# Where the 24 blocks of modulation weights are loaded and multiplied in a two-layer trunk kernel

## The chip, the cores and the metric

The kernel runs on one core of one Trainium2 chip. Its time is the device time of one execution in microseconds, and a figure for a kernel is the median of several runs. Engines are named as in the profile: PE (matrix products), PEld (its weight loads), DVE (vector), ACT (scalar), POOL (GpSimd) and SP (sync). SP and POOL issue the DMAs.

## The reference

384 tokens of width 1024 (128 of context, 256 latent) pass two layers. In every layer `mod_w[l]` (1024 x 6144) turns two conditioning vectors (one for context, one for latents) into six rows of 1024 each, and these enter at four places:

```
m    = split(silu(cond) @ mod_w[l] + mod_b[l], 6)
h    = rms_norm(x, norm1_w[l]) * (1 + m[1]) + m[0]
x    = x + m[2] * mixer(h)
h2   = rms_norm(x, norm2_w[l]) * (1 + m[4]) + m[3]
x    = x + m[5] * moe(h2)
```

The mixer of layer 0 is a windowed attention with 8 heads beside a two-way gated recurrence (HGRN), with one input product of 3328 columns ahead of both. The mixer of layer 1 is a latent attention (compressed queries and keys, 16 heads). The mixture of experts has 32 experts of hidden width 256 in 4 groups; a token goes to the two best of its best group. All is in float32.

## The kernel before

**The stages in time.** Layer 0: four blocks of modulation weights, the input product in seven weight blocks with the levels of the recurrence's scan between them, six attention groups (a key head and a token tile each), the output product, routing, and 16 pairs of experts. Layer 1: compressed products, twelve attention groups, output product, routing, 16 pairs. Each engine has one program in this order. PE's results go round eight banks, whose order and draining engine are written out in `matmul_jobs`.

**Modulation.** `mod_w` is cut into 24 blocks of 512 columns (2 MB each); blocks 0 to 11 are layer 0's, 12 to 23 layer 1's, so of each twelve the pairs 0-1, 2-3, ... are the six rows above. SP loads a block (`load`, line 600) into one of three ring slots and then its bias (`load_bias`, line 610). PE's `modulation` (line 878) waits for the load, runs 64 products at line 888, and raises `slot_used`, for which SP's next load into that slot waits. DVE's `modulation` (line 2102) adds the bias and counts `modrow_ready`. For a shift or scale row a later step `turned` (PE line 866, DVE line 2082) transposes it into per-feature columns. A gate row (blocks 4, 5, 10, 11, 16, 17, 22, 23) is stored to `mod_dram` by POOL (`gate_rows`, line 714) and read back spread over all partitions into `GATE` (`spread_gate`, line 721).

**Where the blocks run.** Blocks 0 to 3 come first. Blocks 4 to 17 run inside the input product, two to a weight block (`mod_within`, `mod_behind`), all through ring slot 2, while the weight blocks go through slots 0 and 1. Block 18 runs after two tiles of the output product, and 19 to 23 in the routing (`assign`, PE line 1150; `route`, DVE line 1871): two ahead of the product for positions in the experts (`pos`), two ahead of the product that orders the pairs (`slot`, line 1168), one behind it. SP issues the loads of 19 to 23 (`late_modulations`, line 622) in its `pairs` (line 632), ahead of pair 2. Layer 1's own weights use the three slots in turn after that.

**The experts.** There are three sets of buffers for a pair's weights. SP issues pairs 0 and 1 when the mixer is done, pair 2 when all ring slots are free (the third set lies over the ring), and pair i from 3 on when pair i - 3 has been read; pair 3's first half needs only half of pair 0's gate and up product (`gu_half`; lines 647 and 650). POOL's `pairs` (line 739) gathers the tokens of a pair from `h2_dram` by an indirect DMA (line 749), one buffer ahead of PE, and scatters the results to `y_dram`. PE's `pairs` (line 1174) transposes the gathered tokens (line 1184), then runs gate, up and down products.

**Clearing.** `y_dram` of both layers (3 MB each) is set to zero by POOL with two DMAs from a tile `ZERO`, early in the input product; SP and POOL wait for `y_cleared`.

**Attention.** PE's `attention` (line 971) issues the scores of group n + 1, then `results(n)` (line 1036; layer 0 line 1049, layer 1 line 1056), which needs the probabilities that ACT and DVE made and turned. DVE and ACT have the same order of groups.

Of the kernel before, what the change touches and what calls it, by code (L numbers as in the profile page):

```python
# [4 lines left out]
P = 128  # L5
# [53 lines left out]
def turned_before(n):  # L59

    m = n - (1 if n < MOD_FIRST else 2)
    return m if m >= (0 if n < MOD_FIRST else MOD_FIRST) and n < MOD_LATE and not is_gate(m) else None


WIN_ORDER = (3, 4, 2, 0, 1, 5, 6)
MODS_PER_BLOCK = 2
TURNED_BY_SCALAR = (1, 2)
MOD_IN_ATTENTION = {}
MOD_LATE = 18
LEVELS_AFTER_GROUP = {2: (0, 1), 4: (2,), 5: (3,), 6: (4,), 8: (5,), 9: (6,), 10: (DIAG,)}  # L70
# [19 lines left out]
def matmul_jobs():  # L90
# [12 lines left out]
    def attention(layer):  # L103
# [76 lines left out]
    for layer in range(2):  # L180
        if layer == 0:
            for n, b in enumerate(WIN_ORDER):
                kind, block = ("qff", b - 2) if 2 <= b < 5 else ("qkv", b) if b < 2 else ("vg", b - 5)
                for i in range(GH if kind == "qff" else NT):
# [7 lines left out]
                    if mod_within(n, i) is not None:  # L192
                        modulation(mod_within(n, i))
# [24 lines left out]
        if layer == 0:  # L218
            late((), (18,))
# [21 lines left out]
def build(nc, I, O, mod_dram, h2_dram, *y_dram):  # L241
# [12 lines left out]
    with ExitStack() as ctx:  # L254
# [73 lines left out]
        ZERO = cut(22400, (D,))  # L328
# [269 lines left out]
        def _(sp):  # L598
            over = [None]

            def load(n):
# [5 lines left out]
                if key[0] == "mod" and key[1] <= MOD_LATE:  # L607
# [13 lines left out]

            def late_modulations():

                for m in (19, 20):
                    load(blockno[("mod", m)])
# [1899 lines left out]
```

## Time and profile before

| | us |
|---|---|
| runs, median (of 3) | 1157.47 |
| runs, lowest and highest | 1154.17, 1159.48 |
| profiled execution, span | 1161.8 |
| PE busy | 971.1 (84%) |
| DVE busy | 437.1 (38%) |
| ACT busy | 241.4 (21%) |
| POOL busy | 107.6 (9%) |

The profile is of one execution, whose span runs from its first to its last instruction. Busy time of an engine is the time in which one of its instructions ran. Times within the trace count from the span's start.

### The profile page before, as it was taken

The numbers are of one execution on the slowest core, as the hardware profiler recorded it, in microseconds if no ns is written. First come the engines' busy times: TensorE is split into PE (matmuls) and PEld (weight loads), VectorE is DVE, ScalarE is ACT, GpSimd is POOL, SyncE is SP. The second block draws the span as 40 slices with busy tenths as digits, with TensorE's granted clock in tenths as the row PEclk, the third lists the DMA queues.
The fourth block names the chain that finished last, engine by engine and source line by source line (L and its number), as shares of the span: only waits on it lengthen the run. The fifth ranks groups of instructions, "written<-read, shape, count | busy, mean of one in ns | idle before, by whom it ended". The sixth has DMA issues, their size and how long they took to land.

```text
span 1161.8 us, 15188 instructions
## 1 busy us (share of the span) xinstructions
PE 971.1 (84%) x6262; PEld 513.3 (44%) x6262; DVE 437.1 (38%) x942; ACT 241.4 (21%) x525; POOL 107.6 (9%) x131
## 2 busy tenths in 40 slices
PE   3779988879799799987878699999894799988785
PEld 3546556446546533333333364555444333333242
DVE  1432736367623423221221622545335233222135
ACT  2134232224212001000001312544212110000012
POOL 0500010000000111111112100000000111111100
PEclk8889999998998799999898899999997799999998
DMA  9996657560196799999999611003456499999992
GB/s 356 340 348 247 216 188 273 204 234 19 73 389 241 269 404 424 425 425 424 426 424 316 233 46 41 1 1 145 194 244 268 174 421 423 425 425 426 424 398 90
DMA packets 84744, 320.83 MB, mean 276 GB/s; under 512 B 10155, under 2 KB 13755, under 8 KB 60864
## 3 DMA queue, kind: packets, MB, share of 16 engines
q1 hardware_dynamic: 69200, 288.86, 62.2%
q0 software_dynamic: 13696, 26.14, 6.6%
q10 hardware_dynamic: 1776, 4.81, 1.0%
q8 instruction: 53, 0.87, 0.3%
q14 instruction: 19, 0.16, 0.0%
HBM read 312.95 MB, written 26.53 MB: 292 GB/s over the span
## 4 chain that ended last, share of the span: by engine, by line
PE 52%; DMA 27%; DVE 8%; SPq 6%; ACT 4%; issue 2%; DVEq 0%; ACTq 0%; PEldq 0%; POOLq 0%
PE bank L848 25%; DMA ARENA<-in_moe_w_up 19%; PE bank L1197 9%; DMA ARENA<-in_mod_w 7%; PE bank L888 4%; PE bank L1227 3%; SPq L647 3%; DMA ARENA<-h_dram,ARENA 1%; PE bank L1056 1%; SPq L650 1%; PE bank L1086 1%; ACT ARENA L1469 1%; PE bank L1184 1%; PE bank L1023 1%; PE bank L856 1%
## 5 line engine op out<-in xcount | busy, mean ns | idle before, releaser
L1197 PE MATMUL bank<-ARENA 128*64 128x512 f32 x960 | 227.9, 630 | 39.5 <-DMA ARENA<-in_moe_w_up 37.9
L848 PE MATMUL bank<-ARENA,hT 128*128 128x512 f32 (+3 forms) x480 | 189.7, 554 | 4.5 <-PE bank L888 2.0
L1197 PEld LDWEIGHTS bank<-ARENA 128*64 128x64 f32 x960 | 77.9, 145 | 186.5 <-issue 184.2
L848 PEld LDWEIGHTS bank<-ARENA,hT 128*128 128x128 f32 x480 | 92.4, 195 | 94.3 <-issue 81.5
L1227 PE MATMUL bank<-ARENA 128*64 128x512 f32 x512 | 116.9, 599 | 15.2 <-ACT ARENA L1537 15.2
L1981 DVE TENSOR_TENSOR ARENA<-bank,ARENA 128x256 f32<-128x256 f32 x32 | 13.6, 424 | 252.6 <-ACT ARENA L1527 243.8
L1527 ACT ACTIVATE ARENA<-bank 128x256 f32<-128x256 f32 x32 | 12.3, 385 | 381.6 <-PE bank L1197 352.9
L888 PE MATMUL bank<-ARENA,cond 128*32 128x128 f32 x1536 | 57.5, 313 | 37.3 <-DMA ARENA<-in_mod_w 36.6
L749 POOL DMA_INDIRECT ARENA<-h_dram,ARENA x32 | 36.6, 1143 | 548.8 <-DVE ARENA L1968 327.7
L1996 DVE SCALAR_TENSOR_TENSOR GATE<-bank,ARENA,GATE 128x512 f32<-128x512 f32 x60 | 42.3, 746 | 85.4 <-PE bank L1227 85.4
L848 PE MATMUL bank<-hT,ARENA 128*128 128x384 f32 x192 | 65.7, 502 | 6.6 <-DVE hT L2143 5.4
L888 PEld LDWEIGHTS bank<-ARENA,cond 128*32 128x32 f32 x1536 | 49.2, 126 | 45.1 <-DMA ARENA<-in_mod_w 27.1
L1227 PEld LDWEIGHTS bank<-ARENA 128*64 128x64 f32 x512 | 33.9, 137 | 76.1 <-issue 54.8
L848 PE MATMUL bank<-ARENA 128*128 128x384 f32 (+3 forms) x192 | 58.0, 532 | 2.6 <-DVE ARENA L2405 1.6
L848 PEld LDWEIGHTS bank<-hT,ARENA 128*128 128x128 f32 x192 | 37.1, 196 | 33.2 <-DVE hT L2143 5.6
L1184 PEld LDWEIGHTS bank<-ident,ARENA 128*128 128x128 f32 x256 | 32.2, 196 | 33.9 <-issue 22.7
L1184 PE MATMUL bank<-ident,ARENA 128*128 128x128 f32 x256 | 38.7, 297 | 9.0 <-DMA ARENA<-h_dram,ARENA 9.0
L1409 ACT ACTIVATE ARENA<-X 128x1024 f32<-128x1024 f32 x15 | 15.8, 1055 | 130.9 <-DVEq L1853 85.6
L848 PEld LDWEIGHTS bank<-ARENA 128*128 128x128 f32 (+1 forms) x192 | 28.8, 172 | 31.0 <-issue 17.4
L1985 DVE SCALAR_TENSOR_TENSOR GATE<-GATE,ARENA 128x1024 f32<-128x1024 f32 x32 | 40.8, 1275 | 0.0
L754 POOL DMA_INDIRECT y_dram<-GATE,ARENA x28 | 28.1, 1003 | 135.7 <-DVE GATE L1996 130.6
L1758 DVE TENSOR_REDUCE smallp<-bank 128x1 f32<-128x384 f32 (+2 forms) x68 | 32.6, 480 | 13.8 <-PE bank L1027 13.4
(313 smaller groups left out, 1011.3 us busy)
## 6 DMA issues: line engine op xcount, KB each, us to landing
ARENA<-in_moe_w_down SPq DMA_DIRECT2D x32, 2048.0 KB, 33.0
ARENA<-in_moe_w_gate SPq DMA_DIRECT2D x30, 2048.0 KB, 29.8
ARENA<-in_moe_w_up SPq DMA_DIRECT2D x30, 2048.0 KB, 34.3
ARENA<-in_mod_w SPq DMA_DIRECT2D x24, 2048.0 KB, 10.0
ARENA<-in_even_w_in SPq DMA_DIRECT2D x6, 2048.0 KB, 10.0
y_dram<-ARENA POOLq DMA_DIRECT2D x2, 3072.0 KB, 15.4
ARENA<-y_dram SPq DMA_DIRECT2D x6, 1024.0 KB, 18.2
GATE<-mod_dram POOLq DMA_DIRECT2D x8, 512.0 KB, 4.7
```

The lines of the kernel that those rows point to most:

```text
L647: sp.dma_start(gu[:, :, g, lo:hi], src[:, :, lo:hi]).then_inc(landed, 16)
L749: pool.indirect_dma_start(XG, None, h2_dram, bass.IndirectOffsetOnAxis(ap=IDX[:, i:i + 1], axis=0), bounds_check=TOK - 1, oob_is_err=False ...
L754: pool.indirect_dma_start(y_dram[layer].rearrange("j t d -> (j t) d"), bass.IndirectOffsetOnAxis(ap=PUT[:, i:i + 1], axis=0), YS, None, bo ...
L848: last = nc.tensor.matmul(out, lhs(c), rhs(c), start=(c == 0), stop=(c == chunks - 1))
L888: last = nc.tensor.matmul(out[32 * j:32 * j + 32, 0:P], cond[:, c, :], w[:, c, j * P:(j + 1) * P], start=(c == 0), stop=(c == DC - 1))
L1184: last = nc.tensor.transpose(banks[c // 4][:, (c % 4) * P:(c % 4 + 1) * P], XG[:, c::DC], ident[:])
L1197: last = nc.tensor.matmul(banks[2 + i % 2][64 * e:64 * e + 64, :], XGT[:, c, 64 * e:64 * e + 64], w[:, e, :, c, :], start=(c == 0), stop=( ...
L1227: last = nc.tensor.matmul(banks[5 + n][64 * e:64 * e + 64, :], ACTT[:, c, 64 * e:64 * e + 64], w[:, e, c, n * 512:(n + 1) * 512], start=(c ...
L1409: link(nc.scalar.activation(MIX[:, t, :], X[:, t, :], ACT.Square, scale=D ** -0.5, accum_out=small[:, t:t + 1]))
L1758: link(v.tensor_reduce(out=sp_[:, 16 + i:20:len(share)], in_=b[:, 0:len(hs) * nk].rearrange("p (h k) -> p h k", k=nk), axis=AX, op=ALU.max))
L1985: v.scalar_tensor_tensor(out=GS, in0=GATE[:, 1, 1, :], scalar=LATENT[:, i:i + 1], in1=GATE[:, 1, 0, :], op0=ALU.mult, op1=ALU.add).then_in ...
L1996: ins = v.scalar_tensor_tensor(out=y[:, cs], in0=banks[5 + n][:, :], scalar=SHARE[:, i:i + 1], in1=GS[:, cs], op0=ALU.mult, op1=ALU.mult)
```

## The change

Modulation is spread over the whole program. Before layer 0's attention there are now blocks 0 to 10, one behind each of the seven weight blocks. Blocks 11, 12 and 13 run after the results of groups 0, 1 and 2 of layer 0's attention, 14 and 15 in layer 0's routing (ahead of `pos` and of `slot`), 16 to 21 after the results of groups 0 to 5 of layer 1's attention, 22 and 23 in layer 1's routing. Blocks 4 to 15 pass ring slot 2, blocks 16 to 23 slot 0, for which the first of layer 1's query weights (`uq`, 0) is released after the first group of heads. SP loads block 15 (23 in layer 1) between pair 1 and pair 2, in place of `late_modulations`. Rows from 12 on take the places in the arena that those from 18 on had.

POOL clears `y_dram` of a layer inside that layer's attention (`clear_results`), from 512-wide zeros, and waits for it before its gathers. Its load of layer 1's router weights moves behind layer 1's other parameters. The gate rows 22 and 23 and their spreading stand round the first two gathers of layer 1. DVE waits for `y_cleared` before the first residual add, and two of its adds are linked by a semaphore.

```diff
 def turned_before(n):
 
     m = n - (1 if n < MOD_FIRST else 2)
-    return m if m >= (0 if n < MOD_FIRST else MOD_FIRST) and n < MOD_LATE and not is_gate(m) else None
+    return m if m >= (0 if n < MOD_FIRST else MOD_FIRST) and n not in (14, 15, 16, 17, 22, 23) and not is_gate(m) else None
 
 
 WIN_ORDER = (3, 4, 2, 0, 1, 5, 6)
-MODS_PER_BLOCK = 2
 TURNED_BY_SCALAR = (1, 2)
-MOD_IN_ATTENTION = {}
-MOD_LATE = 18
+MOD_LATE = 12
+IN_ROUTING = ((14, 15), (22, 23))
+MOD_AFTER = ({0: ((), (11,)), 1: ((), (12,)), 2: ((), (13,)), 4: ((12, 13), ())},
+             {0: ((), (16,)), 1: ((), (17,)), 2: ((), (18,)), 3: ((), (19,)), 4: ((), (20,)), 5: ((), (21,)), 7: ((20, 21), ())})
 LEVELS_AFTER_GROUP = {2: (0, 1), 4: (2,), 5: (3,), 6: (4,), 8: (5,), 9: (6,), 10: (DIAG,)}
 
 
-def mod_within(n, i):
-
-    return MOD_FIRST + MODS_PER_BLOCK * n if i == (1 if n < 3 else 0) else None
-
-
 def mod_behind(n):
 
-    return MOD_FIRST + MODS_PER_BLOCK * n + 1
+    return MOD_FIRST + n
 
 
...
-        ZERO = cut(22400, (D,))
+        ZERO = [MIX[:, 0, 0:512], cut(22240, (512,))]
...
         for n in range(nwin):
-            mod_block(MOD_FIRST + MODS_PER_BLOCK * n)
             mod_block(mod_behind(n))
             big_block(n + 2)
-        for m in range(MOD_LATE, MODS):
-            mod_block(m, (2, 2, 1, 0, 2, 1)[m - MOD_LATE])
-        layer1 = [(("dkv",), rows(I["mla_w_dkv"][0], DC), (DC, KVR + RD)),
-                  (("dq",), rows(I["mla_w_dq"][0], DC), (DC, QR)),
-                  (("ukv",), rows(I["mla_w_ukv"][0], 2), (2, 2048))]
+        for m in range(mod_behind(nwin), 16):
+            mod_block(m)
+        add_block(("dkv",), rows(I["mla_w_dkv"][0], DC), (DC, KVR + RD), 0)
+        add_block(("dq",), rows(I["mla_w_dq"][0], DC), (DC, QR), 1)
+        add_block(("ukv",), rows(I["mla_w_ukv"][0], 2), (2, 2048), 2)
         for n in range(2):
-            layer1.append((("uq", n), rows(I["mla_w_uq"][0], 3)[:, :, n * 768:n * 768 + 768], (3, 768)))
+            add_block(("uq", n), rows(I["mla_w_uq"][0], 3)[:, :, n * 768:n * 768 + 768], (3, 768), n)
+        for m in range(16, 22):
+            mod_block(m, 0)
         for n in range(2):
-            layer1.append((("wout", 1, n), wout[1][:, :, n * 512:n * 512 + 512], (DC, 512)))
-        for n, (key, src, shape) in enumerate(layer1):
-            add_block(key, src, shape, n % RING)
+            add_block(("wout", 1, n), wout[1][:, :, n * 512:n * 512 + 512], (DC, 512), 2 - n)
+        for m in range(22, MODS):
+            mod_block(m, 0)
...
-                if key[0] == "mod" and key[1] <= MOD_LATE:
+                if key[0] == "mod":
...
                 sp.wait_ge(mixer_done, layer + 1)
-                sp.wait_ge(y_cleared, 32)
+                if layer:
+                    sp.wait_ge(y_cleared, 32)
                 for i in range(PAIRS):
-                    if i == SETS - 1 and layer == 0:
-                        late_modulations()
+                    if i == SETS - 1:
+                        load(blockno[("mod", IN_ROUTING[layer][1])])
                     if i == SETS - 1:
...
-            for n in range(blockno[("mod", MOD_LATE)] + 1):
+            for n in range(blockno[("mod", IN_ROUTING[0][1])]):
...
-            for n in range(first1 + RING, len(blocks)):
+            for n in range(first1 + RING, blockno[("mod", 23)]):
                 load(n)
             pairs(1)
...
+            def clear_results(layer):
+
+                pool.wait_ge(zero_made, layer + 1)
+                dma(y_dram[layer].rearrange("j t d -> (j t) d").rearrange("(p r) (h d) -> p (r h) d", p=P, h=2),
+                    ZERO[layer].unsqueeze(1).to_broadcast([P, 4 * NT, 512]), y_cleared)
...
+                pool.wait_ge(y_cleared, 16 * (layer + 1))
...
                 gather(0)
-                if layer == 0:
+                if layer == 1:
                     gate_rows(22)
                     gate_rows(23)
                 gather(1)
+                if layer == 1:
+                    spread_gate(1, 1)
...
-            pool.wait_ge(zero_made, 1)
-            for layer in range(2):
-                dma(y_dram[layer].rearrange("j (t p) d -> p (j t) d", p=P), ZERO.unsqueeze(1).to_broadcast([P, 2 * NT, D]), y_cleared)
             gate_rows(4)
             gate_rows(5)
             spread_gate(0, 0)
-
-            gate_rows(10)
-            gate_rows(11)
-            spread_gate(0, 1)
             emptied_now(pool, ("qkv", 1, 0))
             dma(O[2][0, 0].rearrange("s h d -> s (h d)"), QKVt[:, 0, 512:640], stored)
             dma(O[3][0, 0].rearrange("s h d -> s (h d)"), QKVt[:, 0, 640:768], stored)
-            gate_rows(16)
-            gate_rows(17)
+            gate_rows(10)
             pool.wait_ge(out_ready, 1)
             dma(ST[:, 0, :].rearrange("p (h e) -> p h e", h=GH), I["state_hgrn"][0, 0, 0].rearrange("h k v -> k h v"), l1params_in)
             dma(ST[:, 1, :].rearrange("p (h e) -> p h e", h=GH), I["state_hgrn"][0, 0, 1].rearrange("h k v -> k h v"), l1params_in)
+            clear_results(0)
+            gate_rows(11)
+            spread_gate(0, 1)
...
 
-            router(1)
-            pool.wait_ge(placed, NT)
-            spread_gate(1, 0)
             pool.wait_ge(experts_over, 1)
...
-            spread_gate(1, 1)
             pool.wait_ge(out_ready, 4)
             dma(O[5][0, 0], CQ[:, 0, QR:QR + KVR], stored)
             dma(O[6][0, 0], CQ[:, 0, QR + KVR:], stored)
+            router(1)
+            clear_results(1)
+            gate_rows(16)
+            gate_rows(17)
+            pool.wait_ge(placed, NT)
+            spread_gate(1, 0)
 
             pairs(1)
...
                     contract(bank(("qT1", g, 3))[:, 0:2 * P], lambda c: WROT[:, c, rot], lambda c: CQT[:, c, P:TOK], 3)\
                         .then_inc(bank_filled, 1)
+                    if g == 0:
+                        used(("qT1", g, 1), ("uq", 0))
                     if g == 3:
-                        for block in (("ukv",), ("uq", 0), ("uq", 1)):
+                        for block in (("ukv",), ("uq", 1)):
...
-                    if layer == 0 and n in MOD_IN_ATTENTION:
-                        modulation(MOD_IN_ATTENTION[n])
-
+                    late(*MOD_AFTER[layer].get(n, ((), ())))
...
             def assign(layer):
 
-                if layer == 0:
-                    late((18,), (19, 20))
+                modulation(IN_ROUTING[layer][0])
...
-                if layer == 0:
-                    late((19, 20), (21, 22))
+                modulation(IN_ROUTING[layer][1])
...
                 if layer == 0:
-                    late((21,), (23,))
-                emptied_now(pe, ("mod", 23) if layer == 0 else ("slot", layer))
+                    late(IN_ROUTING[0], ())
+                emptied_now(pe, ("modT", 15) if layer == 0 else ("slot", layer))
```

On DVE the calls of `modulation` and `late` follow the same places.

## Rows read from the trace of the kernel before

**Rows 1.** The page's head.

```profile
span 1161.8 us, 15188 instructions
```

**Rows 2.** Stretches: bounds, length, busy by engine (PE, PEld, DVE, ACT, POOL), clock, DMA share, GB/s.

```profile
42.00:248.60 206.60, 184.11 (x2009) 110.36 (x2009) 91.02 (x127) 60.30 (x60) 18.69 (x30) 0.96 0.68 243
248.60:312.60 64.00, 49.70 (x325) 37.02 (x326) 48.97 (x121) 26.83 (x84) 4.18 (x6) 0.89 0.20 76
666.00:827.40 161.40, 149.80 (x838) 92.48 (x839) 67.63 (x227) 60.40 (x164) 1.09 (x2) 0.95 0.13 44
915.10:1127.00 211.90, 185.77 (x886) 74.03 (x882) 56.92 (x81) 18.86 (x45) 29.92 (x29) 0.98 1.01 416
```

**Rows 3.** Modulation products, 42 to 249 us: group (busy, mean ns, idle before); one block.

```profile
L888 PE MATMUL bank<-ARENA,cond 128*32 128x128 f32 x896 | 30.7, 295 | 17.4 <-DMA ARENA<-in_mod_w 17.0 <-PE bank L848 0.3
...
54.86 1.95 PE L888 MATMUL bank<-ARENA,cond 128*32 128x128 f32 x64
```

**Rows 4.** Loads of `mod_w`: one issue (KB, us to landing); all 24.

```profile
ARENA<-in_mod_w SPq DMA_DIRECT2D x1, 2048.0 KB, 8.7
...
DMA to landing us min/median/max: 8.4/10.0/16.9
```

**Rows 5.** PE in order of time (start, length): layer 0's first three attention results.

```profile
270.16 1.12 PE L1049 MATMUL bank<-ARENA 128*64 128x256 f32 x4
...
275.69 1.52 PE L1049 MATMUL bank<-ARENA 128*64 128x256 f32 x12
...
283.04 1.52 PE L1049 MATMUL bank<-ARENA 128*64 128x256 f32 x12
```

**Rows 6.** Order of time in layer 0's routing, PE and POOL; brackets: idle before.

```profile
375.10 3.26 PE L888 MATMUL bank<-ARENA,cond 128*32 128x128 f32 x64
...
387.41 3.07 PE L888 MATMUL bank<-ARENA,cond 128*32 128x128 f32 x64 [2.25 <-DMA ARENA<-in_mod_w]
...
395.68 1.09 POOL L749 DMA_INDIRECT ARENA<-h_dram,ARENA  x1 [112.50 <-DVE ARENA L1968]
...
399.14 1.97 PE L1184 MATMUL bank<-ident,ARENA 128*128 128x128 f32 x8 [2.26 <-DMA ARENA<-h_dram,ARENA]
```

**Rows 7.** SP's issues for pairs 2 and 3 (both layers); layer 1's slot product.

```profile
397.99 0.48 SPq L650 DMA_DIRECT2D ARENA<-in_moe_w_down  x1
...
407.19 0.37 SPq L647 DMA_DIRECT2D ARENA<-in_moe_w_gate  x1
...
869.80 0.37 SPq L647 DMA_DIRECT2D ARENA<-in_moe_w_gate  x1
...
897.95 2.77 PE L1168 MATMUL bank<-ARENA,GATE 128*128 128x32 f32 x12 [6.04 <-DVE ARENA L1954]
...
915.09 0.37 SPq L647 DMA_DIRECT2D ARENA<-in_moe_w_gate  x1
```

**Rows 8.** DMA issues, layer 0: pair 2's last part, POOL's second gather.

```profile
ARENA<-in_moe_w_down SPq DMA_DIRECT2D x1, 2048.0 KB, 18.3
...
ARENA<-h_dram,ARENA POOLq DMA_INDIRECT x1, 9.7
```

**Rows 9.** The chain that ended last, in order of time: last expert load per layer.

```profile
583.69 44.17 DMA ARENA<-in_moe_w_up
...
1091.36 35.63 DMA ARENA<-in_moe_w_up
```

**Rows 10.** PE in order of time: layer 1's attention results of five groups.

```profile
744.22 0.66 PE L1056 MATMUL bank<-ARENA 128*64 128x128 f32 x8
...
749.90 2.83 PE L1056 MATMUL bank<-ARENA 128*64 128x128 f32 x24 [0.53 <-ACT ARENA L1516]
...
767.69 1.53 PE L1056 MATMUL bank<-ARENA 128*64 128x128 f32 x24
...
772.09 0.66 PE L1056 MATMUL bank<-ARENA 128*64 128x128 f32 x8
...
777.09 2.77 PE L1056 MATMUL bank<-ARENA 128*64 128x128 f32 x24 [0.53 <-ACT ARENA L1516]
```

More of the change, by code:

```diff
@@ L217, in matmul_jobs @@
         project(layer, 1)
-        if layer == 0:
-            late((), (18,))
         to_features("h2T", layer, 0)
@@ L620, in load_bias @@
                     sp.dma_start(bias_of(m)[g:g + 97:32, :], bias).then_inc(modbias_in[m % 2], 16)
-            def late_modulations():
-                for m in (19, 20):
-                    load(blockno[("mod", m)])
-                    load_bias(m)
-                for m in (21, 22, 23):
-                    load(blockno[("mod", m)])
-                for m in (21, 22, 23):
-                    load_bias(m)
             def pairs(layer):
@@ L1059, in results @@
                     last.then_inc(bank_filled, 1)
-                    if layer == 0 and n in MOD_IN_ATTENTION:
-                        modulation(MOD_IN_ATTENTION[n])
+                    late(*MOD_AFTER[layer].get(n, ((), ())))
                 if layer == 1:
@@ L1134, in project_and_route @@
                 project(layer, 1)
-                if layer == 0:
-                    late((), (18,))
                 normalised(layer, 0)
@@ L1150, in assign @@
             def assign(layer):
-                if layer == 0:
-                    late((18,), (19, 20))
+                modulation(IN_ROUTING[layer][0])
                 new_input()
@@ L1162, in assign @@
                     .then_inc(bank_filled, 1)
-                if layer == 0:
-                    late((19, 20), (21, 22))
+                modulation(IN_ROUTING[layer][1])
                 new_input()
@@ L1170, in assign @@
                 if layer == 0:
-                    late((21,), (23,))
-                emptied_now(pe, ("mod", 23) if layer == 0 else ("slot", layer))
+                    late(IN_ROUTING[0], ())
+                emptied_now(pe, ("modT", 15) if layer == 0 else ("slot", layer))
             def pairs(layer):
@@ L1315, in _ @@
                                     near_level(levels[0])
-                                if mod_within(nth, t) is not None:
-                                    modulation(mod_within(nth, t))
                         else:
@@ L1323, in _ @@
                                     .then_inc(bank_filled, 1)
-                                if mod_within(nth, h) is not None:
-                                    modulation(mod_within(nth, h))
                             used(key, ("win", b))
@@ L1784, in modulations @@
                 def modulations(n):
-                    if layer == 0 and n in MOD_IN_ATTENTION:
-                        modulation(MOD_IN_ATTENTION[n])
+                    late(*MOD_AFTER[layer].get(n, ((), ())))
                 if layer == 1:
@@ L1925, in route @@
                 feed(v.tensor_tensor(SEL[:, NT + 2, :], SEL[:, NT + 1, :], SEL[:, 2, :], ALU.add))
-                if layer == 0:
-                    late((18,), (19, 20))
+                modulation(IN_ROUTING[layer][0])
                 b = filled(dve, ("pos", layer))
@@ L1954, in route @@
                 feed(v.tensor_tensor(pairs_of, pairs_of, LOHI[:, 5, :].unsqueeze(2).to_broadcast([P, 2 * NT, PAIRS]), ALU.mult))
-                if layer == 0:
-                    late((19, 20), (21, 22))
+                modulation(IN_ROUTING[layer][1])
                 b = filled(dve, ("slot", layer))
@@ L1971, in route @@
                 if layer == 0:
-                    late((21,), (23,))
+                    late(IN_ROUTING[0], ())
             def pairs(layer):
@@ L2145, in _ @@
             feed(ins)
+            v.memset(ZERO[0], 0.0).then_inc(zero_made, 1)
             dve.wait_ge(lb_in, 32)
@@ L2362, in _ @@
                 else:
+                    v.memset(ZERO[1], 0.0).then_inc(zero_made, 1)
                     def squares(b, lo, n):
@@ L2420, in _ @@
                         emptied_by_me(v.tensor_copy(hT[:, 4:8, t * P:(t + 1) * P], b[:, :].rearrange("p (c n) -> p c n", c=4)))
+                if layer == 0:
+                    dve.wait_ge(y_cleared, 16)
                 residual(layer, 0)
@@ L2423, in _ @@
                 residual(layer, 1)
-                if layer == 0:
-                    late((), (18,))
                 dve.wait_ge(modc_ready, 2 * layer + 2)
```

27 lines of the change are left out of this document (8 added, 19 removed).

## The prediction

> **What bounds the kernel now.** I read the page first, then the busy time by stage, then the order of time on TensorE, SP and POOL. The page shows a span of 1161.8 us [rows 1]; the three timed runs have a median of 1157.47. The profiled execution's own time is known only as this span, 4.3 us above the median, so I work out a difference against the span and set it off the median. By stage [rows 2]: in the input projection (42 to 248.6 us) PE is busy 184 of 206.6 us; in layer 0's attention 49.7 of 64.0, with a softmax chain on DVE and ACT in the gaps; in layer 1's mixer 149.8 of 161.4 with DMA at 0.13; in the experts the DMA is full (1.01 at 416 GB/s). So the blocks of `mod_w` go from a stage where they cost TensorE time and waits into one where the DMA idles but TensorE doesn't.
>
> In the experts one event matters: pair 3's first load (it needs half of pair 0's gate and up product) starts the saturated stream. In layer 1 it is issued at 915.09 [rows 7] and the last `moe_w_up` lands at 1091.36 + 35.63 = 1126.99 [rows 9]: 211.9 us. In layer 0: 407.19 to 583.69 + 44.17 = 627.86: 220.7. The difference of 8.8 us is pair 2. In layer 0 it is issued only at 397.99, once block 23 is read, and its last part lands 18.3 us later [rows 7, 8], 9.1 after pair 3's issue. In layer 1 it was issued at 869.80 and is long there.
>
> **1. Input projection: seven blocks fewer.** Fourteen blocks cost 30.7 us of PE, and PE waited 17.0 us for their loads [rows 3]. The reason is the one slot: a block's load starts when the one before is consumed, takes 8.7 us [rows 4], and the next is wanted half a weight block later: on average (206.6 - 30.7 - 17.0) / 14 = 11.3 us, less in the short blocks and where a load takes long. With one block per weight block, 22.7 us apart, every load has landed. A warm block is 1.95 us [rows 3], against a present mean of 30.7 / 14 = 2.19. So 7 x 1.95 = 13.7 remain of 30.7 (-17.0), the waits go (-17.0), and so do, by my estimate, seven hand-overs between products (-1.7) and some transposes of their rows (-1). Against it I put +1 where PE, now faster, gets ahead of ACT's exponentials. Sum **-36** (bounds: -20 if the DVE and ACT chain gives back nearly all waits, -38 if nothing holds). The two clears of `y_dram` (6 MB around 50 us) leave this stage too; one block beside them took 16.9 us to land [rows 4], a wait counted above.
>
> **2. Layer 0's attention: blocks 11, 12, 13 between groups.** Each costs 1.95 us plus about 0.2. Block 11 is there. Group results end at 271.3, 277.2 and 284.5 [rows 5]. In that clock: block 11 runs until 273.5; block 12's load is issued then and lands at 282.3, but PE is ready at 277.2 + 2.2 = 279.4: a wait of 3. DVE stands in the same place (it waits for the block's bank ahead of its drains of the turned probabilities), so the softmax chain waits as well. Block 12 ends at 284.3, block 13 lands at 293.1, and results 2 end about 290.8: a wait of 2.3. It ends at 295, where 284.5 stood: +10.5, of which DVE, which ran ahead with maxima, gives back 1; two transposes cost 0.6. **+10** (bounds: +3 if the present 14 us of PE gaps take the blocks, +15). The 3 MB clear that POOL now issues here, and the gate rows behind it on its queue, are done before DVE asks (block 12 needs row 10 stored); DMA is at 0.20 [rows 2].
>
> **3. Layer 0's routing.** Block 18 goes: -2.2. Blocks 19 to 23 become 14 and 15 with the pattern kept: the first ran at 375.10, the next one's load was issued after it, landed at 387.41 and its product took 3.07 [rows 6]. Block 15 does the same behind SP's wait for block 14, so PE reaches the slot product when it did; DVE has two rows less ahead of its codes: -1. SP issues pair 2 after block 15, at about 390.5 instead of 397. That ends the backlog: **-8.8**. But it is now in flight when POOL's first gather starts at 395.68. That gather took 3.4 us to the first transpose at 399.14 [rows 6]; the second one, beside pair 2, took 9.7 [rows 8]. I take 9, so +5.5 (bounds 0 and +6.5) until pair 3. Sum **-6.5**.
>
> **4. Layer 1's attention: blocks 16 to 21.** PE has 11.6 us free in the whole mixer [rows 2], so the blocks add themselves: 6 x 2.15 = 12.9, four transposes 1.2. All six share slot 0, so each load starts when the last block is consumed and takes 0.15 + 8.6 us. Between group results there are in turn 752.7 - 744.9, 769.2 - 752.7, 772.8 - 769.2 and 779.9 - 772.8 us [rows 10], that is 7.8, 16.5, 3.6 and 7.1, up to the results in front of blocks 17 to 20. Against 8.75 of load: block 17 waits about 1.0, 18 not, 19 waits 5.3 (and then runs slow, +1.1, as the block at 387.41 did), 20 about 1.5, and 21 stands as 18 does, since the pattern repeats by threes. Sum of waits 8.9; present waits of PE there that vanish -1.5: 21.5. **+22** (bounds: +11 if the waits hide, +30 with loads of 10 to 11 us). SP issues the output weights behind block 21's load, some 30 us before they are needed. POOL's router weights, second clear and gate rows stand before pair work only.
>
> **5. Layer 1's routing: blocks 22, 23.** Block 22 has landed long before. Block 23's load is issued when PE has consumed 22, about 886 (378.4, the end of the first block in layer 0's routing [rows 6], plus the 507.9 us between the layers' pair 3 issues), and lands about 895; with a cold product it ends at 897 to 898.5, and the slot product started at 897.95 [rows 7]: no delay, at most 1. Pair 2 moves from 869.80 to about 898 and again meets the first gather: +5.5 (bounds 0 and +6.5). The warmer PE shortens the slot product of 2.77 by up to 0.9. POOL's new load of `GATE` stands behind gather 1; DVE needs it at the end of pair 0's first product, about when it lands: +0.5. **+5.5**.
>
> Sum: -36 + 10 - 6.5 + 22 + 5.5 = **-5.0 us**, so 1152.5 us. What a measurement of this kernel can tell from no change is about 0.5%, 5.8 us: the forecast lies just inside it.
>
> On the size of the waits in 2 and 4: of 24 block loads the fastest landed in 8.4 us, the median in 10.0 [rows 4]. The Trainium skill ("DMA: Bandwidth & Descriptors", Anatomy of one DMA) fits a transfer, for the GpSimd path, as about 2.0 us plus its bytes over 436 GB/s; for 2 MB that would be 6.8 us, an estimate from the page, and no load here comes near it; by it the sum would be about -13.
>
> **The rivals.**
> *A, the blocks hide better:* attention's waits shrink, because loads land sooner or because the groups spread apart under the softmax chain. With loads of 6.8, five waits (3.0, 2.3, 1.0, 5.3, 1.5) lose up to 1.9 each, 8.2, and the slow clock after the longest goes, 1.1: some -9.5 more, 1143. For it: the 14 of 64 us in layer 0's attention in which PE stands idle; against it the minimum of 8.4.
> *B, gathers aren't slowed:* if the engines alternate between POOL's queue and SP's, half a megabyte at half of 416 GB/s costs 2.5 us instead of 1.2, so +1.3 per layer instead of 5.5: 1144. Against it: the 9.7 us. The Trainium skill says (same page, Queues, rings and completion order) that each DMA engine goes round its rows of queues by packets; that is this mechanism, and the trace's 9.7 speaks against so small a price.
> *C, slower:* the loads in slots 2 and 0 land late, since POOL's clears, stores and state loads now fall into the attentions. Each us above 8.7 lengthens five waits; at 10.9 us the gain of 5.0 plus 5.8 is gone (5 x 2.2 = 11), and at 13, which the load beside another has shown (16.9 the longest [rows 4]), it is 5 x 4.3 = 21 more: 1174; at 11.5, 1166. For it: the median of 10.0; against it DMA shares of 0.20 and 0.13.
> *D, the projection doesn't get as short as its PE work:* the DVE and ACT chain holds it, -20 instead of -36: 1168. Against it: the chain's work is 91 and 60 us in 206 [rows 2]. This is the case in which the change doesn't do what it says.
>
> **Numbers.** Main case 0.50, with its own range 1147 to 1159 (0.17 of it below 1151.7, the limit of "faster"); A 0.16; B 0.10; C 0.15 (0.10 beyond 1163.3); D 0.09 (0.05 beyond). Faster 0.43, same 0.42, slower 0.15. The range has to reach A and B and leave out most of C and D: 1141 to 1165.
>
> **What would show it.** Step 1: no wait of `mod_w` product for its load after 60 us, and the transposes of queries begin near 212 instead of 248.6. Step 2: waits for DMA ahead of blocks 12 and 13, mixer's end near 286. Step 3: pair 3's issue to last `moe_w_up` about 212 in layer 0 too, first gather 8 to 10 us. Step 4: one wait of about 5 us at block 19, the mixer some 183 us long. Step 5: pair 2 issued near the slot product, gather slow again. The forecast is wrong if the projection stays above 180 us, if the first gathers stay under 5, or if the loads in attention take over 11.

## The result, and the profile after

The changed kernel takes 1164.64 us (median of 7 runs, 1158.66 to 1168.35), the kernel before 1155.55 (7 runs, 1152.90 to 1159.48): a ratio of 1.007, 95% interval 1.0046 to 1.0095. It is slower by about 8 us; the forecast was 5 us faster, 1152.5. The time lies inside the range given (1141 to 1165), but the sign is wrong, and the forecast gave 0.15 to "slower".

The profile says less than the runs. The head of the page and the group of modulation products:

```profile
span 1160.2 us, 15186 instructions
...
L875 PE MATMUL bank<-ARENA,cond 128*32 128x128 f32 x1536 | 61.1, 326 | 40.5 <-DMA ARENA<-in_mod_w 39.6
```

All 24 blocks take 61.1 us of PE (57.5 before), with 39.6 us of waits for their loads ahead of them. But the span is 1.6 us *shorter* than in [rows 1], and the program's own time for this execution is 1162.03, 1.8 more than its span. By the same 1.8 the profiled execution of before, which the sum was made against, took 1163.6, 8 us above the median of the runs of before. So one profile of each can't show the result; four of before and two of the changed kernel (all the profiles that the runs below gave) come nearer. I cut the span at events that both kernels have: the query transposes, SP's first load of pair 0 and of pair 3, layer 1's first product. The changed kernel's cuts, in order of time on PE and SP (pair 2's loads are the ones at 367.25 and 892.43):

```profile
217.72 1.50 PE L1312 MATMUL bank<-ident,ARENA 128*128 128x128 f32 x12 [0.33 <-PE bank L875]
...
295.13 0.37 SPq L627 DMA_DIRECT2D ARENA<-in_moe_w_gate  x1
...
367.25 0.37 SPq L627 DMA_DIRECT2D ARENA<-in_moe_w_gate  x1
...
388.52 0.37 SPq L627 DMA_DIRECT2D ARENA<-in_moe_w_gate  x1
...
632.08 14.04 PE L835 MATMUL bank<-ARENA,hT 128*128 128x288 f32 x48 [1.76 <-DVE hT L1721]
...
819.58 0.37 SPq L627 DMA_DIRECT2D ARENA<-in_moe_w_gate  x1
...
892.43 0.37 SPq L627 DMA_DIRECT2D ARENA<-in_moe_w_gate  x1
...
913.94 0.37 SPq L627 DMA_DIRECT2D ARENA<-in_moe_w_gate  x1
```

| stretch | before, four profiles | mean | changed, two profiles | mean | change | forecast |
|---|---|---|---|---|---|---|
| projection, from 42 us | 206.6, 207.7, 204.7, 204.9 | 206.0 | 175.7, 174.8 | 175.2 | -30.7 | -36 |
| layer 0's attention, to pair 0's load | 64.1, 64.1, 65.2, 64.1 | 64.4 | 77.4, 80.7 | 79.1 | +14.7 | +10 |
| output product and routing, to pair 3's load | 94.5, 93.6, 93.9, 100.2 | 95.6 | 93.4, 93.6 | 93.5 | -2.1 | +2.3 |
| layer 0's experts, to layer 1's first product | 259.3, 260.1, 256.7, 250.6 | 256.7 | 243.6, 243.4 | 243.5 | -13.2 | -8.8 |
| layer 1's mixer, to pair 0's load | 160.9, 160.1, 160.3, 160.5 | 160.5 | 187.5, 188.6 | 188.0 | +27.6 | +22 |
| layer 1's output product and routing | 87.7, 87.6, 87.6, 87.6 | 87.6 | 94.4, 93.3 | 93.8 | +6.2 | +5.5 |
| rest | 246.7, 246.6, 246.8, 247.0 | 246.8 | 246.3, 246.7 | 246.5 | -0.3 | 0 |
| sum | | | | | +2.2 | -5.0 |

(The forecast for layer 0's routing is split here into -2.2, -1 and +5.5 ahead of pair 3's load, and -8.8 behind it.) The signs are all as forecast but one, yet the three stages in which PE does the work of the blocks each came out about 5 us worse: 5.3 + 4.7 + 5.6 = 15.6. Experts and routing gave 8 back.

The first row starts at a fixed time, not at an event. The input product itself begins at 42.02 and 42.16 us in the first two profiles of before, at 40.37 and 40.70 in the other two, at 40.71 and 39.74 in the changed kernel's. The first and the third of before:

```profile
42.02 12.91 PE L848 MATMUL bank<-hT,ARENA 128*128 128x384 f32 x32 [5.40 <-DVE hT L2143]
```

```profile
40.37 13.00 PE L848 MATMUL bank<-hT,ARENA 128*128 128x384 f32 x32 [5.34 <-DVE hT L2143]
```

From there to the query transposes it is 206.2 to 207.5 us in the four of before and 177.0 in both of the changed kernel: -29.6. The other 1.1 us of the row lie ahead of the projection.

Stretches of the changed kernel, with busy times and the clock, against [rows 2]: projection, layer 0's attention, layer 1's mixer.

```profile
42.00:217.70 175.70, 166.42 (x1554) 95.62 (x1553) 88.33 (x113) 60.08 (x60) 11.25 (x18) 0.97 0.46 159
217.70:295.10 77.40, 57.95 (x520) 44.13 (x521) 50.47 (x128) 27.39 (x84) 7.59 (x11) 0.85 0.55 200
632.10:819.60 187.50, 163.39 (x1226) 104.54 (x1227) 70.25 (x238) 60.40 (x164) 10.99 (x16) 0.92 0.40 138
```

In the projection PE is busy 166.4 of 175.7 us. In layer 0's attention the granted clock is 0.85 (0.89 before), in layer 1's mixer 0.92 (0.95): PE there is slower, and not only busier. The blocks in the attention stages, in order of time on PE (the bracket is idle time before, and what ended it), layer 0's 12 and 13 and layer 1's 16 to 20 with the results behind block 16:

```profile
251.72 3.64 PE L875 MATMUL bank<-ARENA,cond 128*32 128x128 f32 x64 [3.85 <-DMA ARENA<-in_mod_w]
...
264.93 1.96 PE L875 MATMUL bank<-ARENA,cond 128*32 128x128 f32 x64 [1.47 <-DMA ARENA<-in_mod_w]
```

```profile
710.16 1.96 PE L875 MATMUL bank<-ARENA,cond 128*32 128x128 f32 x64
...
715.26 1.53 PE L1045 MATMUL bank<-ARENA 128*64 128x128 f32 x24 [0.23 <-ACT ARENA L1495]
...
721.04 2.98 PE L875 MATMUL bank<-ARENA,cond 128*32 128x128 f32 x64 [4.25 <-DMA ARENA<-in_mod_w]
...
740.92 1.95 PE L875 MATMUL bank<-ARENA,cond 128*32 128x128 f32 x64
...
751.54 3.64 PE L875 MATMUL bank<-ARENA,cond 128*32 128x128 f32 x64 [4.77 <-DMA ARENA<-in_mod_w]
...
764.01 3.64 PE L875 MATMUL bank<-ARENA,cond 128*32 128x128 f32 x64 [4.00 <-DMA ARENA<-in_mod_w]
```

Five of these blocks wait for their load, 5.3 us in layer 0 and 13.0 in layer 1, and where the wait was near 4 us the block takes 2.98 to 3.64 us instead of 1.95. The loads were hardly late; all 24:

```profile
DMA to landing us min/median/max: 8.4/9.3/16.4
```

The fastest took 8.4 us as before, the median 9.3 instead of 10.0 [rows 4]; those that PE waited for in the attentions took 8.5 to 9.4, in the other profile 8.6 to 11.0. The fit of the Trainium skill that the prediction weighed ("DMA: Bandwidth & Descriptors", Anatomy of one DMA), 6.8 us as an estimate, has again no load here that agrees with it.

### The profile page after: what moved, and what is told of

Same layout as the page of the kernel before. It is cut to its first block, busy times and chain, and to the rows that moved or that the text cites. A ratio compares the mean times of both kernels' runs of the same rounds, so it can differ in the third digit from the quotient of the medians.

```text
span 1160.2 us, 15186 instructions
## 1 busy us (share of the span) xinstructions
PE 965.1 (83%) x6262; PEld 510.4 (44%) x6262; DVE 437.7 (38%) x943; ACT 241.9 (21%) x525; POOL 107.4 (9%) x131
## 4 chain that ended last, share of the span: by engine, by line
PE 59%; DMA 22%; DVE 8%; SPq 5%; ACT 4%; issue 2%; DVEq 0%; ACTq 0%; PEldq 0%; POOLq 0%
PE bank L835 27%; DMA ARENA<-in_moe_w_up 12%; PE bank L1180 12%; DMA ARENA<-in_mod_w 5%; PE bank L1210 5%; PE bank L875 4%; SPq L627 3%; DMA ARENA<-in_moe_w_down 3%; PE bank L1167 2%; DMA ARENA<-h_dram,ARENA 1%; PE bank L1073 1%; PE bank L1045 1%; PE bank L1012 1%; SPq L630 1%; DVE X L2009 1%
## 5 line engine op out<-in xcount | busy, mean ns | idle before, releaser
L875 PE MATMUL bank<-ARENA,cond 128*32 128x128 f32 x1536 | 61.1, 326 | 40.5 <-DMA ARENA<-in_mod_w 39.6
L1506 ACT ACTIVATE ARENA<-bank 128x256 f32<-128x256 f32 x32 | 12.3, 385 | 370.3 <-PE bank L1180 348.7
L875 PEld LDWEIGHTS bank<-ARENA,cond 128*32 128x32 f32 x1536 | 52.1, 132 | 47.5 <-DMA ARENA<-in_mod_w 29.4
L835 PE MATMUL bank<-hT,ARENA 128*128 128x384 f32 x192 | 65.2, 502 | 6.2 <-DVE hT L2118 5.5
L835 PEld LDWEIGHTS bank<-hT,ARENA 128*128 128x128 f32 x192 | 37.5, 197 | 32.8 <-DVE hT L2118 5.7
L1388 ACT ACTIVATE ARENA<-X 128x1024 f32<-128x1024 f32 x15 | 15.8, 1055 | 125.8 <-DVEq L1831 83.0
```

Source lines behind the costliest of these rows:

```text
L835: last = nc.tensor.matmul(out, lhs(c), rhs(c), start=(c == 0), stop=(c == chunks - 1))
L875: last = nc.tensor.matmul(out[32 * j:32 * j + 32, 0:P], cond[:, c, :], w[:, c, j * P:(j + 1) * P], start=(c == 0), stop=(c == DC - 1))
L1388: link(nc.scalar.activation(MIX[:, t, :], X[:, t, :], ACT.Square, scale=D ** -0.5, accum_out=small[:, t:t + 1]))
```

## The experiments

Ratios are to the kernel before, run beside them, with 95% intervals. Stretches are those of the table above.

**A second profile of before.** No edit.

> The kernel before, unchanged, for a second profile. Theory 1 (the first profile of before was a long execution, its excess of some 6 to 8 us in the input projection, where two waits for blocks of mod_w of 6.4 and 4.9 us were each followed by a product in 3.64 us): the ratio is 1.000, the span is 1151 to 1156, and the projection from 42 us to the query transposes is 198 to 203 us instead of 206.6, without a wait over 4 us. Theory 2 (the first profile was typical stage by stage, and the change loses time that its own profile does not show): the projection takes 205 to 208 us again.

Ratio 0.9995 (0.9971 to 1.002); the span is 1161.8 again, the projection 207.7, with 15.8 us of waits for `mod_w`. Theory 1 falls for the projection: the waits that the change removes are there each time, 15.8 to 17.0 us in the four profiles of before. This execution too is a long one, 1163.6 us where the median of its runs is 1158.8.

**One part alone: the clears.** In the kernel before, the early clear of `y_dram` is replaced by the changed kernel's `clear_results` in each attention.

```diff
-            for layer in range(2):
-                dma(y_dram[layer]..., ZERO..., y_cleared)
...
             dma(ST[:, 1, :]..., l1params_in)
+            clear_results(0)
...
             dma(O[6][0, 0], CQ[:, 0, QR + KVR:], stored)
+            clear_results(1)
```

> The kernel before with one part of the change alone: y_dram is cleared inside each layer's attention. If the two clears delay loads of mod_w in a typical execution: 4 to 9 us faster than before. If they collide only in some executions, or in the first profile alone: within 2 us of before, with a smaller spread between runs.

Ratio 0.9939 (0.9913 to 0.9966), 7 us faster: this part of the change is a gain. The projection takes 198.6 us instead of 206.0, layer 0's attention 64.1 as before, so the 3 MB cost nothing there. Then, in order of time on SP and PE, pair 2's first load, the first transpose of gathered tokens, pair 3's load:

```profile
387.16 0.38 SPq L647 DMA_DIRECT2D ARENA<-in_moe_w_gate  x1
...
396.01 1.97 PE L1191 MATMUL bank<-ident,ARENA 128*128 128x128 f32 x8 [9.04 <-DMA ARENA<-h_dram,ARENA]
...
404.97 0.37 SPq L647 DMA_DIRECT2D ARENA<-in_moe_w_gate  x1
```

Pair 2's load now stands ahead of the gather, issued at 387.66, whose landing took 8.3 us; and layer 0's experts take 250.5 us, where the mean of before is 256.7. That is the trade of step 3 in another kernel.

**The changed kernel's two routing blocks, both ahead of the position product.** The second one's load goes to ring slot 1, free since the output product.

```diff
-        for m in range(mod_behind(nwin), 16):
-            mod_block(m)
+        mod_block(11); ...; mod_block(14)
+        mod_block(15, 1)
...
-            mod_block(m, 0)
+        mod_block(22, 0)
+        mod_block(23, 1)
...
                 modulation(IN_ROUTING[layer][0])
+                modulation(IN_ROUTING[layer][1])
                 new_input()
                 out = bank(("pos", layer))
```

> The changed kernel, with the second block of each routing loaded into a slot of the output weights and multiplied ahead of the position product, so that pair 2 is issued some 8 us earlier. Theory (the first gather waits in the DMA engines beside pair 2): the first gathers take 3.5 to 6 us instead of 8.1 and 8.5 to landing, pair 3 is issued 4 to 7 us earlier per layer, 8 to 14 us faster than the changed kernel, so at or a little below the kernel before. Rival (the gather is slow for another reason, or the start of pair 3 is held elsewhere): under 3 us.

Ratio 1.0005 (0.9978 to 1.0032), so some 5 to 8 us better than the changed kernel's two ratios, less than expected. The gathers land in 4.2 and 5.1 us, as the theory says. In layer 1 pair 3's load comes 2.9 us earlier; in layer 0 not at all (94.2 us against 93.5). In order of time on PE, the last router product and the first transpose:

```profile
351.86 3.60 PE L836 MATMUL bank<-WR,hT 128*128 128x36 f32 x16 [1.51 <-ACT hT L1404]
...
380.53 1.97 PE L1168 MATMUL bank<-ident,ARENA 128*128 128x128 f32 x8 [6.05 <-DMA ARENA<-h_dram,ARENA]
```

The router's product took 3.60 us, where the same product of the changed kernel took 1.98, and the gather was issued at 376.31, 80.8 us behind pair 0's load instead of 76.4. What the gather gained was given back ahead of it: in part as clock, and in part because the second block's product now stands ahead of the position products, which begin 68.5 us behind pair 0's load instead of 64.7, while PE waits 6.05 us ahead of the slot product, where block 15 runs in the changed kernel.

**Cut loads in the changed kernel's attentions.** One of a block's eight chunks is loaded.

```diff
+                if key[0] == "mod" and key[1] in (12, 13, 16, 17, 18, 19, 20, 21):
+                    view, src = view[:, 0:1, :], src[:, 0:1, :]
```

> The changed kernel with the loads of blocks 12, 13 and 16 to 21 cut to an eighth (their rows are then wrong); the products are all there. If TensorE's waits for these loads are on the path: the waits of 5.3 us in layer 0's attention and 13.0 in layer 1's go, and the slow products behind them (four of 3.0 to 3.64 us), together 18 to 25 us faster than the changed kernel. Rival (the softmax chain would hold PE anyway): under 10 us.

Ratio 0.982 (0.9786 to 0.9853), 1135.6 us: 27 to 29 us less than the changed kernel by its two ratios, above the 18 to 25 expected. Layer 0's attention takes 67.7 us instead of 79.1, layer 1's mixer 167.7 instead of 188.0. The two stretches with busy times and the clock:

```profile
216.40:284.20 67.80, 53.70 (x520) 41.03 (x521) 50.22 (x128) 27.13 (x84) 7.58 (x11) 0.90 0.47 175
626.90:794.60 167.70, 156.54 (x1226) 98.81 (x1227) 70.23 (x238) 60.14 (x164) 10.98 (x16) 0.98 0.27 89
```

PE has the same 520 and 1226 products as in the changed kernel. Against the changed kernel's first profile, 18.3 us of visible waits go and 29.5 us are saved; the other 11.1 us are PE busy for less time, at a granted clock of 0.90 and 0.98 instead of 0.85 and 0.92. Against its second profile it is 21.5 us of waits, 33.8 saved and 12.3 of busy time. And the products alone, nine of them in two stages, cost 3.3 + 7.2 us where PE's work on them is 17.6.

**The blocks after every second group.** Nothing is left out here.

```diff
-MOD_AFTER = ({0: ((), (11,)), 1: ((), (12,)), 2: ((), (13,)), 4: ((12, 13), ())},
-             {0: ((), (16,)), 1: ((), (17,)), ..., 5: ((), (21,)), 7: ((20, 21), ())})
+MOD_AFTER = ({0: ((), (11,)), 2: ((), (12,)), 4: ((), (13,)), 5: ((12, 13), ())},
+             {0: ((), (16,)), 2: ((), (17,)), ..., 10: ((), (21,)), 11: ((20, 21), ())})
```

(Block 21's load is issued behind those of layer 1's output weights.)

> The changed kernel with the attention blocks after every second group instead of every one: 12 and 13 after groups 2 and 4, 17 to 21 after groups 2, 4, 6, 8, 10. Theory 1 (the loss is TensorE waiting for a load that has one group's time, and running slow behind the wait): two groups take more than the 8.7 us of a load, the waits go, and it is 18 to 28 us faster than the changed kernel, 1.0 to 1.7% faster than before. Theory 2 (the cut loads of the earlier run gained by moving fewer bytes or by less contention, not by the waits): under 8 us faster than the changed kernel.

Ratio 0.9868 (0.9837 to 0.9898), 1141.6 us: 21 to 23 us faster than the changed kernel run beside it, and faster than before. Theory 2 falls, since all bytes are loaded. Blocks 17 to 21 in order of time on PE:

```profile
723.10 1.95 PE L875 MATMUL bank<-ARENA,cond 128*32 128x128 f32 x64
...
734.76 1.96 PE L875 MATMUL bank<-ARENA,cond 128*32 128x128 f32 x64
...
757.37 1.96 PE L875 MATMUL bank<-ARENA,cond 128*32 128x128 f32 x64
...
769.62 1.96 PE L875 MATMUL bank<-ARENA,cond 128*32 128x128 f32 x64 [0.36 <-DMA ARENA<-in_mod_w]
...
785.23 3.64 PE L875 MATMUL bank<-ARENA,cond 128*32 128x128 f32 x64 [2.60 <-DMA ARENA<-in_mod_w]
```

Three have no wait, one 0.36 us; only block 21, whose load stands behind the output weights' and took 13.5 us to land, waits 2.60 and then takes 3.64. Layer 0's attention takes 67.7 us, layer 1's mixer 172.4.

**Both edits together.**

> The same, and both blocks of each routing ahead of the position product with their loads in two slots. If the two edits act in different stages, it is a further 3 to 8 us faster than with the attention edit alone; if the slow clock behind the routing's gaps takes the gain of the shorter gathers, within 3 us of it.

Ratio 0.9785 (0.9751 to 0.9818), 1132.2 us: 9.4 less than with the attention edit alone, a little above the 3 to 8 expected. The stretch from pair 0's to pair 3's load is 91.8 us in layer 0 (98.1 with the attention edit alone) and 91.4 in layer 1 (92.5): here the gain stayed.

**Cut loads in the kernel before's projection.** The same cut for blocks 4 to 17.

> The kernel before with the loads of blocks 4 to 17 cut to an eighth (rows then wrong). This prices the waits in the projection. If they cost what the profile of before shows (15.8 to 17.0 us of waits, two or three products at 3.64 us): 18 to 24 us faster than before. If the vector and scalar chain takes back a part of them, as it would in the changed kernel: 8 to 14 us.

Ratio 0.9812 (0.9779 to 0.9844), 22 us. The projection's stretch:

```profile
42.00:227.30 185.30, 179.64 (x2008) 107.06 (x2008) 90.60 (x126) 59.95 (x60) 17.42 (x28) 0.99 0.39 134
```

It is 20.7 us shorter than the mean, with a clock of 0.99; PE's busy time falls by 4.5 from [rows 2]. So the 16 to 17 us of waits were worth their length and some clock on top; the vector and scalar chain took nothing back.

**The changed kernel again.** No edit.

> The changed kernel, unchanged, on the chip of the other runs: ratio 1.004 to 1.010 to the kernel before. A second profile: the waits for loads in layer 1's attention 11 to 15 us, in layer 0's 4 to 7, the projection to the query transposes 174 to 178 us.

Ratio 1.0051 (1.0023 to 1.0078); waits for loads of 14.0 us in layer 1's mixer and 7.5 in layer 0's attention (the upper bound given was 7), the projection 174.8.

**Two more profiles of before.** No edit.

> The kernel before, one more profile. Both profiles of it so far have a span of 1161.8, some 5 us above what the median of its runs leaves. If an execution nearer the median is shorter in the projection (under 204 us, by fewer us of waits or by the clock), the excess that the forecast counted as a saving lies there. If the projection is 206 to 208 again while the span is shorter, the excess lies elsewhere and the saving was real.

> The same once more, for the spread of the stages from one execution to another.

Spans 1157.1 and 1157.0, 4.7 us shorter. The query transposes come 2 to 3 us earlier, but most of that is gained ahead of the input product, which begins 1.6 us earlier; from its start the projection takes 206.3 and 206.2 us, against 206.6 and 207.5. By the expectation's second case the saving counted there was real. The rest lies in layer 0's routing and experts together (350.6 and 350.8 us against 353.8 and 353.7). In the second of them SP issued pair 2's first load 0.45 us after POOL began its gather, at 393.64; in the other three it is 1.4 to 2.0 us:

```profile
394.09 0.38 SPq L647 DMA_DIRECT2D ARENA<-in_moe_w_gate  x1
...
402.13 1.97 PE L1184 MATMUL bank<-ident,ARENA 128*128 128x128 f32 x8 [8.23 <-DMA ARENA<-h_dram,ARENA]
...
411.20 0.37 SPq L647 DMA_DIRECT2D ARENA<-in_moe_w_gate  x1
```

The gather then takes 8.4 us to land (3.3 to 3.5 in the other three), pair 3 comes at 100.2 us instead of 93.9 behind pair 0, and the experts take 250.6 instead of 256.7. The two amounts almost cancel.

**An earlier row in the projection.** On top of both edits DVE takes block 8's row ahead of level 5's exponents.

```diff
-                    exponents(5)
                     modulation(mod_behind(4))
+                    exponents(5)
```

> The version with both edits, and DVE adds the row of block 8 ahead of level 5's exponents instead of behind them. Theory (in the projection TensorE waits 3.7 us for a bank that this row add empties, and runs at half clock for some us behind that wait): the wait goes, the projection to the query transposes is 168 to 172 us instead of 174 to 176, 3 to 8 us faster than without this edit. Rival (the later exponents make TensorE wait at level 4 or 5): within 2 us.

Ratio 0.9797 (0.9769 to 0.9826), 1130.4 us, which is not to be told from 0.9785. In the profile the projection falls from 176.4 to 171.4 us, though the wait is only shortened from 3.74 to 2.63:

```profile
160.16 8.57 PE L837 MATMUL bank<-ARENA,hT 128*128 128x512 f32 x16 [2.63 <-issue]
```

That the edit is worth something is not shown. Of the 5 us, 2.7 are there before block 8 starts (at 155.58 instead of 158.29), which the edit can't touch; 1.1 are the shorter wait, and 1.2 the product behind it, 8.57 us for 9.78, which varies by more without the edit (below).

## Why the prediction was wrong

**Step 1, the projection: -36, measured -30.** The waits and the seven blocks went as written; the cut loads put waits and slow blocks together at 20.7 us, where the sum had 17.0 and, in the block mean of 2.19 us, 14 x 0.24 = 3.4. What failed is the +1 for PE getting ahead of the other engines. PE in order of time, block 8 and the product behind it:

```profile
157.39 1.95 PE L875 MATMUL bank<-ARENA,cond 128*32 128x128 f32 x64
...
163.09 9.97 PE L835 MATMUL bank<-ARENA,hT 128*128 128x512 f32 x16 [3.74 <-DVEq L2090]
```

The product needs a bank that DVE empties when it adds the block's row, and DVE stands in four passes of level 5's exponents: 3.74 us, in each profile of the changed kernel. With 1.5 more at level 2 that is 5.2 where I put 1. I had argued for ACT and never listed what DVE does ahead of a row add. This is rival D's mechanism at a third of its size. Behind the wait the clock falls, in this profile but not in each (the clock is the third figure from the end); first the changed kernel, then the one with blocks after every second group, which has the same projection:

```profile
152.00:162.00 10.00, 7.04 (x199) 5.84 (x187) 9.92 (x13) 3.40 (x3) 0.00 (x0) 1.00 0.51 173
162.00:172.00 10.00, 8.91 (x14) 3.85 (x15) 1.99 (x3) 0.00 (x0) 0.00 (x0) 0.66 0.66 251
```

```profile
152.00:162.00 10.00, 5.96 (x172) 4.52 (x172) 9.77 (x13) 3.15 (x2) 0.00 (x0) 1.00 0.71 251
162.00:172.00 10.00, 10.00 (x118) 4.72 (x117) 0.61 (x1) 3.25 (x2) 0.00 (x0) 1.00 0.49 174
```

At 0.66 the product takes 9.97 us, at 1.00 it took 7.13: 2.8 us more that the step didn't have, beside the 4.2 of waits. (The query transposes come 5.0 us apart in these two profiles; the other 2.2 us lie ahead of block 8, which starts at 157.39 and at 155.24.)

**Step 2, layer 0's attention: +10, measured +15.** The waits were forecast at 3.0 and 2.3 and were 3.9 and 1.5, in the other profile 3.5 and 4.0. What the step left out is that the product behind such a wait runs at 3.3 to 3.6 us, and that the transposes behind it are slow too. I priced that once, for block 19, though [rows 6] show 3.07 us behind a wait of 2.25.

**Step 4, layer 1's mixer: +22, measured +28, with the worst wrong term in it.** The waits were put at 1.0, 0, 5.3 and 1.5 and came as 4.25, 0, 4.77 and 4.00. I took the time between two groups' results from [rows 10] as it stood and let the load run against all of it. Block 16 ended at 712.12 and results 1 at 716.79: 4.7 us, where I had 7.8. Two things went off. The results of 749.90 were slow in that profile, 2.83 us for 1.53. And ahead of them PE had run its scores in small groups with waits for ACT between them, from 746.64 to 749.38:

```profile
746.64 0.99 PE L1023 MATMUL bank<-ARENA 64*128 64x128 f32 x4
...
747.80 0.48 PE L1023 MATMUL bank<-ARENA 64*128 64x128 f32 x2 [0.17 <-ACT ARENA L1469]
```

In the changed kernel the softmax chain goes on while PE multiplies block 16, and the same scores run from 713.88 to 715.03, without a wait:

```profile
713.88 0.71 PE L1012 MATMUL bank<-ARENA 64*128 64x128 f32 x8
```

Block 20 likewise had 4.6 us where I had 7.1. Block 19 had 3.9 where I had 3.6: between those two results PE had waited for nobody in the profile of before, and nothing went off. So three of five loads, of 8.5 to 8.7 us, landed 4 to 5 us after PE wanted them. On the other hand I let the blocks add all of their 12.9 us of PE work; with the waits gone, by cut loads, they and their transposes add 7.2. The waits with the slow products behind them cost 188.0 - 167.7 = 20.3 us, where the sum had 8.9: that is the term that failed most.

**Steps 3 and 5 held in their mechanism.** The gathers beside pair 2, from 371.54 and 896.34 on, landed after 8.1 and 8.5 us, and PE waited:

```profile
379.68 1.97 PE L1167 MATMUL bank<-ident,ARENA 128*128 128x128 f32 x8 [10.20 <-DMA ARENA<-h_dram,ARENA]
...
904.87 1.97 PE L1167 MATMUL bank<-ident,ARENA 128*128 128x128 f32 x8 [10.75 <-DMA ARENA<-h_dram,ARENA]
```

Rival B is out. The Trainium skill's rule that each DMA engine goes round the queues that have work by packets ("DMA: Bandwidth & Descriptors", Queues, rings and completion order) doesn't let one expect that half a megabyte waits so long; no run here shows at what point in the engines it waits. Ahead of pair 3, layer 0's routing got 2.1 us shorter, where I had 2.3 longer. One of the four profiles of before has the slow gather itself; against the other three the change is -0.5: 6.5 us less up to the gather, where I had 3.2, and 6.0 more from there on, where I had 5.5. Behind pair 3's load the experts gained 13.2, not 8.8. Up to the last `moe_w_up` landed it is 8.9 (219.5 us in the mean of before, 210.7 and 210.6 in the changed kernel), as forecast. The other 4 lie after that load: to layer 1's first product it is 37.2 us in the mean of the four profiles of before, and 632.08 - 599.25 = 32.8 in both of the changed kernel's. Products of the last experts there in the first profile of before, in the kernel with the clears moved, and in the changed kernel:

```profile
627.90 6.58 PE L1207 MATMUL bank<-ARENA 128*64 128x256 f32 x32 [3.45 <-DMA ARENA<-in_moe_w_up]
...
642.76 2.46 PE L1248 MATMUL bank<-GATE,ARENA 128*128 128x512 f32 x4 [2.70 <-issue]
```

```profile
621.81 3.67 PE L1214 MATMUL bank<-ARENA 128*64 128x256 f32 x32 [1.19 <-DMA ARENA<-in_moe_w_up]
...
633.65 1.95 PE L1255 MATMUL bank<-GATE,ARENA 128*128 128x512 f32 x4 [2.59 <-issue]
```

```profile
598.91 4.05 PE L1190 MATMUL bank<-ARENA 128*64 128x256 f32 x36
...
610.21 1.95 PE L1231 MATMUL bank<-GATE,ARENA 128*128 128x512 f32 x4 [1.67 <-DVE ARENA L1972]
```

In the four of before PE is busy 24.0 to 26.9 us of this stretch at a granted clock of 0.81 to 0.87, in the changed kernel 22.4 us at 0.91: some 3 of the 4 us are slow products, behind a wait for the last load of 3.45 us in the first profile, which the changed kernel doesn't have. The changed kernel also no longer spreads gate rows here (POOL's queue moved 2.7 MB before, 0.7 MB now), a move that I had costed at nothing. But that can be 1 us at most of it: the kernel with the clears moved spreads the same rows here (2.5 MB) and takes 33.7 us. Its wait ahead of the product with `GATE` is 2.59 us, as before, instead of 1.67; that the rows cause this wait is argued, not tried.

**The rivals.** C named the right side and nearly the right time, 1166, but not the mechanism: the loads that PE waited for landed as [rows 4] promise, but for one of 11.0 us, and the waits grew because PE came sooner. A fell: the waits grew instead of shrinking, and no load took under 8.4 us. None of the three signs by which the forecast was to be known as wrong appeared: the projection stayed under 180 us, the first gathers took over 8, the loads in the attentions up to 11.0. What failed, the time that is left for a load between two blocks, was under none of them.

**The base.** I worked out a difference against one execution of 1161.8 us and set it off the median. The four profiles of before average 1159.4, the two of the changed kernel 1161.6: +2.2, while the runs give +6 to +8. The gap lies in which executions were profiled: all four of before took 3.5 to 8 us more than the median of their runs, those of the changed kernel 2.6 us less and as much as theirs. In which stage a median execution of before is shorter, no profile here shows; that stays open.

**So the change is two things of opposite sign:** taking the clears away from the projection's loads, 7 us faster alone; and spreading blocks through one slot with one group's time per load, 13 to 15 us slower on top. With two groups per load and pair 2 issued early in the routing, the changed kernel is 2.2% faster than before.

## What to carry to other kernels

When work is put into a chain with one buffer, the time left for the next load is not the interval between the two places in the old trace. Where the engine waited for others in that interval, they go on while it does the new work, and up to the length of the work goes off (here 7.8 us became 4.7, of which 1.3 was a slow product in the old trace); where it waited for nobody, nothing goes off (3.6 stayed 3.9). Write that down for each place. Price a wait of TensorE with the slow products behind it: in the two attentions 18.3 and 21.5 us of waits cost 1.6 times their length, in the projection of before 16 to 17 us cost 21. Before a sum is made against one profile, take two or three, and see how far that execution lies from the median.

## What the runs showed of the hardware

In executions of one and the same projection the granted clock behind one wait of 3.7 us was 0.66, 0.71 or 1.00 over the next 10 us, and the product there took 9.97, 9.98 or 7.13 us. The Trainium skill ("TensorE: Matmul & The Clock Gate", HAM oscillation) describes waits for data that send each following burst to the lower of the two clock levels, 1.2 of 2.4 GHz; the blocks of 3.64 us against 1.95 behind such waits agree with that, and the 1.00 shows that it doesn't follow every time. And whether a gather lands in 3.3 to 3.5 or in 8.4 us went, in four executions of the one unchanged kernel, with whether SP issued pair 2's load 0.45 us or 1.4 us and more after POOL began the gather.
